# Expert outputs added into a DRAM array by indirect DMAs instead of by one-hot products on TensorE

**Profiler page.** How to read it: one execution, slowest core, us unless ns; L and a number is a source line. 1 busy time by engine, 2 the same in 40 slices (tenths; PEclk the granted TensorE clock), 3 DMA queues, 4 the chain that set the end, 5 groups by cost and what they waited for, 6 DMA issues and landing times.

```text
span 2352.9 us, 27251 instructions
## 1 busy us (share of the span) xinstructions
PE 2243.2 (95%) x10012; PEld 1538.6 (65%) x10012; DVE 1758.1 (75%) x1951; ACT 1273.1 (54%) x1352; POOL 195.4 (8%) x226
## 2 busy tenths in 40 slices
PE   7999999999988999999999898999989999999996
PEld 2867868768654666666666555777646666666663
DVE  4684765757767899898989734555378989999897
ACT  4212213202235777877777534444457778777774
POOL 1000000000022000111000110000120101110001
PEclk9999999999998999999999999999999999999998
DMA  7533434425445999999999510001269999999992
GB/s 274 161 116 117 135 116 152 153 90 170 125 152 196 344 352 361 354 355 347 352 345 357 178 37 3 29 8 38 92 232 348 349 347 366 362 342 348 339 356 97
DMA packets 167652, 529.15 MB, mean 225 GB/s; under 512 B 13525, under 2 KB 22282, under 8 KB 167306
## 3 DMA queue, kind: packets, MB, share of 16 engines
q1 hardware_dynamic: 162954, 515.35, 60.9%
q0 software_dynamic: 2304, 8.39, 1.0%
q10 hardware_dynamic: 2304, 4.20, 0.5%
HBM read 516.72 MB, written 11.17 MB: 224 GB/s over the span
## 4 chain that ended last, share of the span: by engine, by line
PE 90%; DVE 4%; ACT 3%; issue 1%; POOL 1%; DMA 0%; SPq 0%; POOLq 0%; ACTq 0%; DVEq 0%
PE ps L1784 86%; PE ps L1787 4%; ACT W_HI L338 0%; DVE IDX L1464 0%; DVE B L1291 0%; DVE X L1292 0%; ACT W L338 0%; DMA REGION<-in_ada_b_dram 0%; DVE MIXREG L1463 0%; ACT B L768 0%; POOL SMALL L610 0%; DVE ROUTE L1466 0%; ACT QN_HI L338 0%; POOL SMALL L609 0%; ACT GATE L952 0%
## 5 line engine op out<-in xcount | busy, mean ns | idle before, releaser
L1501 DVE TENSOR_TENSOR W_LO<-RAW_W,W_HI 128x2048 fp32r<-128x2048 f32 x384 | 867.6, 2288 | 74.7 <-ACT W_HI L338 70.9
L338 ACT ACTIVATE W_HI<-RAW_W 128x2048 fp32r<-128x2048 f32 x384 | 726.4, 1916 | 189.8 <-PE ps L1784 188.8
L1784 PE MATMUL ps<-W_HI,XET_HI 128*80 128x512 f32 x1056 | 338.5, 399 | 12.3 <-DVE B L1542 5.8
L1784 PE MATMUL ps<-W_LO,XET_HI 128*80 128x512 f32 x1056 | 332.1, 393 | 0.0
L1784 PE MATMUL ps<-W_HI,XET_LO 128*80 128x512 f32 x1056 | 332.1, 393 | 0.0
L1784 PEld LDWEIGHTS ps<-W_HI,XET_HI 128*80 128x80 f32 x1056 | 155.6, 148 | 98.5 <-DVE B L1542 6.7
L1784 PEld LDWEIGHTS ps<-W_LO,XET_HI 128*80 128x80 f32 x1056 | 156.9, 149 | 89.9 <-issue 3.4
L1784 PEld LDWEIGHTS ps<-W_HI,XET_LO 128*80 128x80 f32 x1056 | 156.6, 148 | 87.3 <-issue 0.9
L1248 DVE SCALAR_TENSOR_TENSOR ADA_SUM<-ADA_RAW,NCOL,ADA_SUM 128x512 f32<-128x512 f32 x280 | 191.3, 746 | 0.2
L1784 PE MATMUL ps<-W_HI,HTE_HI 128*80 128x512 f32 x480 | 152.5, 399 | 0.0
L1784 PE MATMUL ps<-W_LO,HTE_HI 128*80 128x512 f32 x480 | 149.5, 393 | 0.0
(11 more groups left out here) (273 smaller groups left out, 3554.5 us busy)
## 6 DMA issues: line engine op xcount, KB each, us to landing
RAW_W<-in_moe_w_gate_dram SPq DMA_DIRECT2D x128, 1024.0 KB, 5.6
RAW_W<-in_moe_w_up_dram SPq DMA_DIRECT2D x128, 1024.0 KB, 5.9
RAW_W<-in_moe_w_down_dram SPq DMA_DIRECT2D x128, 1024.0 KB, 5.3
ADA_RAW<-in_ada_w_dram SPq DMA_DIRECT2D x80, 512.0 KB, 3.6
RING_RAW<-in_ret_w_in_dram SPq DMA_DIRECT2D x48, 512.0 KB, 4.6
W<-in_ada_w_dram SPq DMA_DIRECT2D x4, 2048.0 KB, 14.1
RING_RAW<-in_ret_w_out_dram SPq DMA_DIRECT2D x16, 512.0 KB, 4.6
xn_rows<-B SPq DMA_DIRECT2D x8, 512.0 KB, 13.1
```

The costliest lines, as they stand in the source:

```text
L338: return nc.scalar.activation(out, in_, ACT.Copy, scale=scale)
L1501: V_.tensor_tensor(W_LO[:, slot], RAW_W[:, slot], W_HI[:, (place + i) % HSLOTS].bitcast(F32), ALU.subtract).then_inc(MS_["lo"], 1)
L1784: return T.matmul(out, lhsT, rhs, start=first, stop=last)
```

**Starting point.**

| what | value |
| --- | --- |
| median of 3 | 2362.28 us (2355.03 to 2363.04) |
| profiled execution: time, span | 2354.72 us, 2352.9 us |
| granted TensorE clock, mean | 0.986 |
| busy share of TensorE (PE), VectorE, ScalarE, GpSimd | 95%, 75%, 54%, 8% |
| share of PE in the chain that ended last | 90% |
| DMA moved | 529.15 MB, mean 225 GB/s |
| weight loads of the mixtures | 384 of 1024 KB, median 5.3 to 5.9 us from issue to landing |
| indirect gathers of rows | 16, median 5.8 us to landing |

**Computes.**

```python
def expert_choice_ffn(h, w_router, w_gate, w_up, w_down):
    cap = EC_CAPACITY_FACTOR * n // N_EXPERTS
    affinity = jax.nn.softmax((h @ w_router).astype(jnp.float32), axis=-1)
    gate, idx = lax.top_k(jnp.swapaxes(affinity, 1, 2), cap)
    xe = jax.vmap(lambda hb, ib: hb[ib])(h, idx)
    a = jnp.einsum('becd,edf->becf', xe, w_gate)
    u = jnp.einsum('becd,edf->becf', xe, w_up)
    ye = jnp.einsum('becf,efd->becd', jax.nn.silu(a) * u, w_down) * gate[..., None]
    return jax.vmap(lambda yb, ib: jnp.zeros((n, d), yb.dtype).at[ib.reshape(-1)].add(yb.reshape(-1, d)))(ye, idx)
```

**Patch.** The outputs of experts 0 to 13 no longer pass through one-hot products. ScalarE writes the gated 80 rows to one of two buffers YS, and GpSimd issues an indirect DMA that adds them (`compute_op=ALU.add`) into the rows of a DRAM array `y_rows` (640 x 1024 float32). The array is cleared from the zeroed YB2 at the start of the mixture and loaded back into YB2 before the last pair's outputs are added, in the old way. One scatter begins only when the one before has landed, and an output is taken out of PSUM only when all scatters before it have landed. Two small lists, SIDX (row numbers) and GS (gates), are made with the routing. In the diff YS lies in SBUF past the other buffers.

```diff
+            YS = sb("YS", [P, 2, D], mixture_memory)
+        y_rows = nc.dram_tensor("y_rows", [TOK, D], F32).ap()
 ...
 # SyncE
+                sp.wait_ge(MS_["zero"], per_layer["zero"] * layer + 2)
+                sp.dma_start(y_rows.rearrange("(t p) d -> p t d", p=P), YB2).then_inc(wr_rows, 16)
 ...
                 for q in range(4):
                     mix_load(layer, 24 * PAIRS - 4, 20, q, (NE - 1, 2, q), False)
+                sp.wait_ge(MS_["y_acc"], per_layer["y_acc"] * (layer + 1))
+                sp.dma_start(YB2, y_rows.rearrange("(t p) d -> p t d", p=P)).then_inc(wr_rows, 16)
 ...
 # GpSimd
-                def combine_rows(pair):
-                    if pair:
-                        pool.wait_ge(MS_["c_mm"], b["c_mm"] + 4 * pair)
-                    nc.gpsimd.tensor_scalar(CT[:].rearrange("p t n -> p (t n)"), STEP1[:], RG[:, 0, pair:pair + 1], None, ALU.is_equal).then_inc(MS_["ct"], 1)
+                def scatter(e):
+                    pool.wait_ge(MS_["y_ev"], b["y_ev"] + e + 1)
+                    pool.wait_ge(*((MS_["y_acc"], b["y_acc"] + 16 * e) if e else (wr_rows, b["wr_rows"] + 32)))
+                    nc.gpsimd.indirect_dma_start(out=y_rows, out_offset=bass.IndirectOffsetOnAxis(ap=SIDX[0:ROWS, e:e + 1], axis=0), in_=YS[0:ROWS, e % 2, :],
+                                                 in_offset=None, compute_op=ALU.add).then_inc(MS_["y_acc"], 16)
 ...
                 for pair in range(PAIRS):
                     if pair + 2 < PAIRS:
                         fetch_rows(pair + 2)
-                    combine_rows(pair)
+                    if pair:
+                        scatter(2 * pair - 1)
                     if pair + 2 < PAIRS:
                         prompt_columns(pair + 2)
+                    if pair + 1 < PAIRS:
+                        scatter(2 * pair)
 ...
 # ScalarE
+                def expert_out(e, odd, first, done):
+                    act.wait_ge(MS_["used"], b["used"] + done)
+                    if not first:
+                        act.wait_ge(MS_["y_acc"], b["y_acc"] + 16 * e)
+                    act_copy(YS[0:ROWS, odd, :].rearrange("p (a n) -> p a n", a=2), ps[0:ROWS, 4:6, :], GS[0:ROWS, bass.ds(e, 1)]).then_inc(MS_["y_ev"], 1)
 ...
 # VectorE, in each turn
-                    if not first:
-                        expert_out_lo(p - 1, 1)
-                        for t in range(NLAT):
-                            split_until(down_b + COMBINE_AT[t] - 1)
-                            accumulate(p - 1, t)
-                        if not par:
-                            accumulate_prompt(quad - 1)
 ...
+                dve.wait_ge(wr_rows, b["wr_rows"] + 48)
                 last_rows(0)
 ...
 # TensorE, in each turn
-                        up(base, place, down_b, 1, 4, COMBINE_AT[0])
-                        for t in range(NLAT):
-                            combine(p - 1, t, 6, t)
-                            up(base, place, down_b, 1, COMBINE_AT[t], COMBINE_AT[t + 1])
-                        if not par:
-                            combine_prompt(p - 1, quad - 1, 6, NLAT)
+                        up(base, place, down_b, 1, 4, 16)
```

More of the change, by code:

```diff
@@ L47 @@
 AHEAD = HSLOTS - 1
-COMBINE_AT = (5, 8, 11, 14, 16)
 EPS = 1e-6
@@ L143, in trunk @@
             MIXREG = sb("MIXREG", [P, 440], mixture_memory)
+        with ExitStack() as mixture_memory:
+            sb("BEFORE_YS", [P, 29056], mixture_memory)
+            YS = sb("YS", [P, 2, D], mixture_memory)
         with ExitStack() as attention_memory:
@@ L251, in trunk @@
         RG, PRG = take(2, PAIRS), take(2, PAIRS // 2)
+        GS = take(NE)
         take = carve(B1[:].rearrange("p t d -> p (t d)"), NLAT * D)
@@ L256, in trunk @@
         xn_rows = nc.dram_tensor("xn_rows", [LAT, D], F32).ap()
+        y_rows = nc.dram_tensor("y_rows", [TOK, D], F32).ap()
+        SIDX = IDX[:, CAP:CAP + NE]
         take = carve(REGION, 8960)
@@ L355, in trunk @@
                 "hi", "lo", "used", "xh", "xl", "t_lo", "y_lo", "sil", "h", "t_mm", "t_ev", "y_ev",
-                "half", "xg_tr", "xt_ev", "xtp", "ct", "ctp", "c_mm", "c_ev", "cp_mm", "cp_ev", "zero")
+                "half", "xg_tr", "xt_ev", "xtp", "ct", "y_acc", "c_mm", "c_ev", "cp_mm", "cp_ev", "zero")
         MS_ = {n: sem("mix_" + n) for n in MIXN}
-        wr_in, xn_out, xg_in = sem("wr_in"), sem("xn_out"), sem("xg_in")
+        wr_rows, xn_out, xg_in = sem("wr_rows"), sem("xn_out"), sem("xg_in")
         def first_unit(p, first):
@@ L375, in trunk @@
         per_layer = dict(lg_mm=1, lt_ev=1, lgt=1, lgs=1, ex=1, aff=1, afft=1, pick=3, pick_tr=3, rows=1, ohp=1, xp_mm=2, xp_ev=2,
-                         hi=UNITS, lo=UNITS, used=2 * UNITS, xh=2 * PAIRS, xl=2 * PAIRS, t_lo=2 * NE, y_lo=NE + 1, half=1, sil=NE, h=NE, t_mm=2 * NE,
-                         t_ev=2 * NE, y_ev=NE + 2, xg_tr=PAIRS, xt_ev=PAIRS, xtp=PAIRS, ct=PAIRS, ctp=PAIRS // 2, c_mm=4 * PAIRS, c_ev=4 * PAIRS, cp_mm=PAIRS // 2, cp_ev=PAIRS // 2, zero=2)
+                         hi=UNITS, lo=UNITS, used=2 * UNITS, xh=2 * PAIRS, xl=2 * PAIRS, t_lo=2 * NE, y_lo=3, half=1, sil=NE, h=NE, t_mm=2 * NE,
+                         t_ev=2 * NE, y_ev=NE + 2, xg_tr=PAIRS, xt_ev=PAIRS, xtp=PAIRS, ct=2, y_acc=16 * (NE - 2), wr_rows=48, c_mm=NLAT, c_ev=NLAT, cp_mm=1, cp_ev=1, zero=2)
         ADA_TILES = [(0, 2, 4), (0, 2, 5), (1, 3, 0), (1, 3, 1), (1, 3, 2)]
@@ L536, in mix_all @@
                     sp.wait_ge(MS_["lg_mm"], layer)
-                sp.dma_start(WR[:], a["moe_w_router"][layer].rearrange("(k p) e -> p k e", p=P)).then_inc(wr_in, 16)
+                sp.dma_start(WR[:], a["moe_w_router"][layer].rearrange("(k p) e -> p k e", p=P)).then_inc(wr_rows, 16)
                 sp.wait_ge(*((MA["mo_mm"], 2 * NT) if layer else (out_mm, 2 * NT * HEADS)))
@@ L555, in mla_loads @@
                     sp.dma_start(W[:, 2 + g, 0:2304].rearrange("p (k n) -> p k n", k=3), wq[g]).then_inc(w_in[2 + g], 16)
-                sp.wait_ge(MS_["cp_mm"], PAIRS // 2)
+                sp.wait_ge(MS_["cp_mm"], 1)
                 sp.dma_start(CKC, a["cache_mla_ckv"][0, 0]).then_inc(MA["ctx_in"], 16)
@@ L690, in mix_pool @@
                 prompt_columns(1)
+                nc.gpsimd.tensor_scalar(CT[:].rearrange("p t n -> p (t n)"), STEP1[:], RG[:, 0, PAIRS - 1:PAIRS], None, ALU.is_equal).then_inc(MS_["ct"], 1)
+                nc.gpsimd.tensor_scalar(CTP[:], STEP1[:, 0:P], PRG[:, 0, PAIRS // 2 - 1:PAIRS // 2], None, ALU.is_equal).then_inc(MS_["ct"], 1)
                 for pair in range(PAIRS):
@@ L927, in hidden, with second_last_expert_out @@
                         act_copy(to[:, 4 * half:4 * half + 4, :], ps[:, 6 + half, 0:4 * ROWS].rearrange("p (c r) -> p c r", c=4)).then_inc(MS_["t_ev"], 1)
-                def expert_out(pair, quad, odd, par, done):
+                def expert_out(e, odd, first, done):
[3 more added lines that the diff above has]
+                    act_copy(YS[0:ROWS, odd, :].rearrange("p (a n) -> p a n", a=2), ps[0:ROWS, 4:6, :], GS[0:ROWS, bass.ds(e, 1)]).then_inc(MS_["y_ev"], 1)
+                def second_last_expert_out(done):
                     act.wait_ge(MS_["used"], b["used"] + done)
                     act.wait_ge(MS_["zero"], b["zero"] + 2)
[L932 to L935, removed]
+                    act.wait_ge(MS_["y_acc"], b["y_acc"] + 16 * (NE - 2))
+                    act_copy(YE_HI[0:CAP, :].rearrange("p (a n) -> p a n", a=2), ps[0:CAP, 4:6, :], RG[0:CAP, 1, PAIRS - 1:PAIRS])
+                    act_copy(YEP[64:64 + CAPP, :].rearrange("p (a n) -> p a n", a=2), ps[CAP:ROWS, 4:6, :],
+                             PRG[64:64 + CAPP, 1, PAIRS // 2 - 1:PAIRS // 2]).then_inc(MS_["y_ev"], 1)
                 def last_expert_out(half):
@@ L1000, in turn @@
                     if not first:
-                        expert_out(p - 1, quad if par else quad - 1, 1, 1 - par, 2 * base + down_b)
+                        expert_out(2 * p - 1, 1, False, 2 * base + down_b)
                     split_until(up_b)
@@ L1013, in turn @@
                         hidden(2 * p + 1, 2 * base + down_a)
-                    expert_out(p, quad, 0, par, 2 * base + down_a)
+                    if last:
+                        second_last_expert_out(2 * base + down_a)
+                    else:
+                        expert_out(2 * p, 0, first, 2 * base + down_a)
                 turn(0, 0, 0, True, False)
@@ L1027, in squares @@
                 def squares(t):
-                    update_squares(n, t, YB2, B1[:, t % NT, :], *((MS_["c_ev"], b["c_ev"] + 4 * (PAIRS - 1) + t + 1) if t < NLAT else (MS_["cp_ev"], b["cp_ev"] + PAIRS // 2)))
+                    update_squares(n, t, YB2, B1[:, t % NT, :], *((MS_["c_ev"], b["c_ev"] + t + 1) if t < NLAT else (MS_["cp_ev"], b["cp_ev"] + 1)))
                 squares(0)
@@ L1488, in mix_dve @@
                                  PICK[0:NE, 0, 0:CAPP].unsqueeze(1).to_broadcast([NE, NE, CAPP]), ALU.mult).then_inc(MS_["pick"], 1)
```

(80 more changed lines are left out.)

**Forecast.** TensorE sets the pace until the weight stream bounds the mixture: of 31.6 us a layer removed, 0 to 24 is left, taken as 11, so 22 us in all. Predicted 2340 us, range 2306 to 2374.

**After the run.** Run time went down by 2.5%.

The changed kernel takes 2301.89 us, the median of four runs (2300.93 to 2302.94), against 2362.28 us: a ratio of 0.9752, 95% interval 0.9735 to 0.9768.

What follows compares the result with a forecast made beforehand.

Steps and rivals of the forecast that it cites:

- The term for TensorE: Mixture, one-hot and prompt products removed from TensorE: 31.6 us a layer, 63 us for both layers, all on the path.
- the floor of the weight stream: Mixture's DMA: 551 us a layer before, 563 to 576 with adds, against 544 for TensorE alone, so TensorE waits for weights.
- The cost of the adds: Fourteen scatters a layer, 4.6 MB written and as much read again: 12 to 25 us at 374 GB/s.
- Clearing and reading back: The DRAM array, 2.6 MB each way, moved where the DMA is not full: about nothing.
- The way in which the time could have ended slower: Adding descriptors at four times their bytes: 49 us a layer, floor 600 us, kernel about 2410 us; chance of slower 0.21.

**Why the prediction was wrong.**

**The main cause of the gain.** TensorE set the pace before and sets it after, and the removed one-hot products were on its path. With those products alone put back into the changed kernel, results unread, it took 2362.49 us, the time of the kernel before (2362.28 us); without them it takes 2301.89 us. In that kernel VectorE, ScalarE and GpSimd kept their lighter work and the adds stayed, so neither is a part of the gain that can be measured. In the profiled executions the two mixtures together are 59.5 us shorter, and the measured medians differ by 60.4 us.

**The term for TensorE was right.** The sum had 31.6 us a mixture: sixteen products a pair at 0.231 us, and 1.9 us for the prompt products of two pairs. The chains before and after differ by 3.73 us a pair (0.233 us for a product) and by 1.70 us for the prompt products, so by 31.2 us a mixture; the 1.9 us were the sum of listed durations, which overlap. Of the 31.2 us, 29.6 and 29.9 show in the profiled executions: in that of the changed kernel the last 38 products of each mixture took 12.14 and 12.01 us instead of 10.64, at a granted clock of 0.86 and 0.87 instead of 1.00.

**The step that failed: the floor of the weight stream.** The prediction read the DMA engines' busy share of 0.957 as the use of their capacity, so that the DMA's own time was 0.957 x 576 = 551 us a mixture, and with the adds 563 to 576 us; TensorE would begin to wait and lose two thirds of its gain. Measured, TensorE doesn't wait in the changed kernel (300.00 us busy of 300 at 386 GB/s), and the stream's floor with the adds is at most about 524 us: with one of three products left out of the experts, TensorE no longer limits, the stream holds 401 GB/s for 300 us, and a mixture takes 524 us. The share reads 0.96 at 353 GB/s, 1.00 at 375, 1.02 at 386 and 1.03 at 392 and at 401 GB/s, so it stands near 1 long before the limit. The prediction took 374 GB/s, the highest rate of the windows it had, and at best 380 for the limit; this was what TensorE asked for, not what the DMA engines could give.

**What would have told it.** Three readings of the kernel before said that the stream was waiting for TensorE. ScalarE's splits, the first users of a load, spent 47.1 of their 47.2 idle us of 300 waiting for TensorE and none for a load. A load landed 5.6 to 6.1 us after its issue in that stretch, when one unit took 3.0 us, so about two were under way; when the stream is full it is 14 us. And short slices of the same stretch, 7.5 us each, already had 390 to 397 GB/s:

```profile
GB/s 378 390 376 312 323 339 313 332 380 365 388 365 364 377 291 323 358 374 348 390 371 397 347 329 340 239 358 380 389 393 386 347 339 318 299 383 341 345 376 366
```

The series, each over the same 300 us:

| kernel | GB/s | DMA share | load lands after, us | ScalarE's splits wait for loads, us | median, us |
| --- | --- | --- | --- | --- | --- |
| before | 353 | 0.96 | 5.6 to 6.1 | 0 | 2362.28 |
| after, TensorE's products put back | 363 | 0.98 | 5.7 to 6.8 | 0 | 2362.49 |
| after, adds left out | 375 | 1.00 | 5.1 to 5.2 | 0 | 2302.40 |
| after | 386 | 1.02 | 6.8 to 7.9 | 0 | 2301.89 |
| after, every add twice | 392 | 1.03 | 10.2 to 11.5 | 23.9 | 2303.05 |
| after, two of three products | 401 | 1.03 | 13.8 to 14.6 | 45.7 | 2236.04 |

(Where the profile names no load as the end of a wait, it is given as 0; the 45.7 and 23.9 us are sums over the loads named.)

The Trainium skill, HBM Reference, Specifications (TRN2), gives about 358 GB/s as the effective share of a core, and says below it that a core streaming alone measures about 425 GB/s, bounded by its 16 DMA engines. The trace is nearer to the second: 401 GB/s over 300 us with the adds among it, and 417 GB/s in the best slices, by a program on one core.

**The cost of the adds was sized right, but it fell into free room.** The adds were taken to cost their bytes once or twice. GpSimd's DMA queue (q0) took 1.3% of 300 us of all sixteen engines for three gathers before the change, and 6.3% for three gathers and nine adds after it. So an add of 0.328 MB takes 0.050 x 300 / 9 = 1.67 us, or 5.1 us for a MB, where the weight loads of the same stretch take 2.6 (95.4% of 300 us for 111.11 MB). That is about twice; the gathers' share is taken from the kernel before, and with the 1.7% that they took in the kernel without adds it is 1.5 us and 4.7 us for a MB. Without the adds the kernel takes 2302.40 us, with every add twice 2303.05 us: neither can be told from 2301.89 us. The way in which the time could have ended slower, an add at several times its bytes, did not come.

**Clearing and reading back were rightly put at nothing.** The array is cleared at 718.5 us. It is read back at 1274.3 us and has landed 14.1 us later, at 1288.4 us; VectorE adds the first one-hot products to it at 1306.6 us. No row shows an engine waiting for it. But the reading back did not fall where the DMA is not full, as the prediction had it: the slices of 2.25 us just ahead of it are at 404 to 424 GB/s. No run left it out.

**What is not settled.** Against the profiled execution of before, that of after loses 5.9 us between the mixtures and 1.5 and 1.4 us at their ends, at a lower granted clock. The code there is the same. The medians differ by 60.4 us, close to the 62.4 us that the chains give for two mixtures, so nothing of the clock is put down to the change, but that is argued. Why the clock falls in some executions was not tried.

**What to carry to other kernels.**

A DMA share near 1 (0.96 at 353 GB/s and 1.03 at 401 GB/s here) shows that transfers are always under way, not that more could not be. Ask who waits: if the first engine to use a load waits for the compute engine's buffers and never for a load, and a load lands within two or three times the time that one unit takes (5.6 to 7.9 us at 2.8 to 3.0 us here), the stream has room. It is full when loads land after many times that (14 us at 2.7 us a unit here) and the profile names the loads as what ended the waiting. When a full engine carries small rearranging products, and a queue with room can do the same by adding rows in memory, the whole of those products' time comes back, but only until the stream is full: here about 32 us a mixture are left.

The price of an operation on a full engine is read from the chain, as a piece's time over the operations in it: 20.53 us for 89 products, 22.04 for 96 and the difference between two pieces all gave 0.230 to 0.233 us here. Listed durations overlap and add up to more.

**What the runs showed of the hardware that was not expected.**

An indirect add of 80 rows of 4 KB into DRAM landed in a median of 8.1 us (7.6 to 9.7 for all 28) beside a stream at 386 GB/s, and took the DMA engines about twice the time by the byte of a weight load (4.7 to 5.1 us for a MB against 2.6). The Trainium skill, DMA: Bandwidth & Descriptors, Rules for kernel authors, says that an accumulating DMA reads its destination and writes it later; the doubled time agrees with that.

With every add issued twice, GpSimd's second add, right behind the first, shows 3400 ns at the median against 1426 ns for the first. The kernel's time did not move (2303.05 us against 2301.89); GpSimd was busy for 59.98 of 300 us.

The stream delivered 375 GB/s with loads landing in 5.1 to 5.2 us without the adds, sooner than the 5.6 to 6.1 us at 353 GB/s before the change. Before, the slices of 7.5 us swing between 239 and 397 GB/s; without adds and one-hot products the same 300 us go from 321 to 411. That TensorE then frees slots more evenly, and that this is the reason, is argued from these slices only.
